# Inner values of five FFN groups turned by VectorE in 32x32 blocks and moved by GpSimd, in place of TensorE transposes

### Which function is being tuned?

```python
h2 = rmsnorm(x, norm2_g[l])
val, gate = jnp.split(h2 @ ffn_up[l], 2, axis=-1)
gate = jax.nn.gelu(causal_dwconv(gate, ffn_dw_w[l], ffn_dw_b[l]), approximate=False)
x = x + (val * gate) @ ffn_down[l]
return rmsnorm(x, final_g)
```

### What was edited?

The five groups of four tiles no longer use TensorE for the transpose. VectorE turns the val rows in square blocks of 32x32 (`val_turn`), which leaves each block transposed but in its old place; GpSimd then carries the blocks to their partitions with sixteen copies of 32 partitions x 128 elements (`val_moves`), each of which waits for the one before. `inner_out` reads the result from SBUF and not from PSUM. The last group, of two tiles, is still transposed by TensorE. In the order of VectorE, `inner_out` comes after two tiles' `down_low`, and `inner_low` after a third; in that of ScalarE, `inner_high` comes after three tiles' `down_high`. The output's two transfers now count on one semaphore.

```diff
@@ -45,7 +45,8 @@
 PTAIL = EXT + max(POOL_WINDOWS) - 1
 HROWS = 32
 HKEYS = S - P
-LATE_PLACED = 2 * (P // HROWS) ** 2
+BLOCKS = P // HROWS
+LATE_PLACED = 2 * BLOCKS ** 2
 HALO_PLACED = 1 + PAIRS * (P // HROWS)
 EPS = 1e-6
 MASK = -float(2 ** 17)
@@ -212,6 +213,8 @@
             down_raw_b = sb(w, "down_raw_b", [P, 2, D])
             val_rows = sb(w, "val_rows", [P, BANK])
             inner = sb(w, "inner", [P, GRP, P])
+            val_turned = sb(w, "val_turned", [P, BANK])
+            valT = sb(w, "valT", [P, GRP, P])
         aT = sb(ctx, "aT", [P, HEADS, TT, EXT])
         with ExitStack() as w:
             w_raw = sb(w, "w_raw", [P, W_RING, D_ATTN])
@@ -226,7 +229,7 @@
             ln_centred ln_folded ln_squared ln_scaled ln_affine swish_done
             rows_used x1_ready x1_added x1g_done x1_squared sum2_set x1_high x1_low sum2_ready var2_ready root2_ready rstd2_ready
             col_ready col_set gate_ready gate_read taps_done gelu_done val_high val_low val_ready val_scaled
-            valT_ready inner_done inner_high inner_low down_high down_low down_done
+            val_turns valT_moved valT_ready inner_done inner_high inner_low down_high down_low down_done
             y_ready fin_squared fin_part fg_halved y_gained fin_root fin_rstd act_step dve_step pool_step""".split()
         s = {n: sem(n) for n in names}
         job_read = [sem(f"job_read{b}") for b in range(2)]
@@ -236,7 +239,7 @@
         dma = {}
         for name, slots in (("vecs", 1), ("consts", 1), ("gains", 1), ("small", 1), ("x", X_SLOTS),
                             ("wk", KT), ("wv", W_SLOTS), ("xn", TT), ("own", OWN_SLOTS), ("wout", KT),
-                            ("gate", TT), ("val", 2), ("down", 4), ("xo", 1), ("fg", 1), ("y", 2)):
+                            ("gate", TT), ("val", 2), ("down", 4), ("xo", 1), ("fg", 1), ("y", 1)):
             dma[name] = [sem(f"{name}_loaded{n}") for n in range(slots)]
 
         def vcol(name, n=0, k=1):
@@ -484,9 +487,8 @@
                         slot = LAST_SLOT + f - LAST
                         load("gate", slot, down_rows(f), io["down_w"][f])
             sp.wait_ge(y_done[1], 1)
-            sp.dma_start(out[:, BANK:], fg[:, BANK:]).then_inc(dma["y"][1], 16)
-            for h in range(2):
-                sp.wait_ge(dma["y"][h], 16)
+            sp.dma_start(out[:, BANK:], fg[:, BANK:]).then_inc(dma["y"][0], 16)
+            sp.wait_ge(dma["y"][0], 32)
 
 
         @block.gpsimd
@@ -573,6 +575,25 @@
                 pool.wait_ge(s["x1_added"], b + 1)
                 tt(x1sq[:, 2 * b:2 * b + 2, 0:EXT], x1T[:, 2 * b:2 * b + 2, :], x1T[:, 2 * b:2 * b + 2, :],
                    ALU.mult).then_inc(s["x1_squared"], 1)
+
+            def val_moves(g):
+                n = len(group_tiles(g))
+                if g > 0:
+                    pool.wait_ge(s["inner_done"], g)
+                else:
+                    pool.wait_ge(s["x1_squared"], KT // 2)
+                pool.wait_ge(s["val_turns"], g + 1)
+                turned = val_turned[:, 0:n * P].rearrange("p (f b r) -> p f b r", b=BLOCKS, r=HROWS)
+                for t in range(BLOCKS):
+                    for b in range(BLOCKS):
+                        at = g * BLOCKS ** 2 + t * BLOCKS + b
+                        if at > 0:
+                            pool.wait_ge(s["valT_moved"], at)
+                        nc.gpsimd.tensor_copy(valT[HROWS * b:HROWS * (b + 1), 0:n, HROWS * t:HROWS * (t + 1)],
+                                              turned[HROWS * t:HROWS * (t + 1), :, b, :]).then_inc(s["valT_moved"], 1)
+
+            for g in range(NG - 1):
+                val_moves(g)
 
 
         @block.tensor
@@ -842,13 +863,10 @@
                                 [w[:, k, 0:n] for w in (val_hi, val_lo)], k == 0, k == KT - 1)
                 ins.then_inc(s["val_ready"], 1)
 
-            def val_transposes(g):
-                pe.wait_ge(s["val_scaled"], g + 1)
-                if g == 0:
-                    pe.wait_ge(s["col_set"], 1)
-                else:
-                    pe.wait_ge(s["inner_done"], g)
-                for n in range(len(group_tiles(g))):
+            def last_val_transposes():
+                pe.wait_ge(s["val_scaled"], NG)
+                pe.wait_ge(s["col_set"], 1)
+                for n in range(len(group_tiles(NG - 1))):
                     ins = nc.tensor.transpose(bank[7][:, n * P:(n + 1) * P], val_rows[:, n * P:(n + 1) * P], ident)
                 ins.then_inc(s["valT_ready"], 1)
 
@@ -873,12 +891,8 @@
             pe.wait_ge(s["rstd2_ready"], 1)
             mm(bank[7][:, 0:1], rstd2[:, HALO:], consts[:, 0, 0:1], start=True, stop=True).then_inc(s["col_ready"], 1)
             for g in range(NG - 1):
-                if g > 0:
-                    val_transposes(g)
                 if g + 1 < NG - 1:
                     gate_pair(2 * g + 2)
-                if g == 0:
-                    val_transposes(0)
                 val(g + 1)
                 if g + 1 < NG - 1:
                     gate_pair(2 * g + 3)
@@ -892,7 +906,7 @@
                     if f == GRP * g and g == NG - 3:
                         gate_pair(2 * NG - 2)
                     if f == GRP * g + 1 and g == NG - 2:
-                        val_transposes(NG - 1)
+                        last_val_transposes()
 
 
             pe.wait_ge(s["inner_low"], NG)
@@ -1099,6 +1113,8 @@
                 act.wait_ge(s["val_ready"], g + 1)
                 if g == 0:
                     act.wait_ge(s["col_set"], 1)
+                else:
+                    act.wait_ge(s["val_turns"], g)
                 A(val_rows[:, 0:n], bank[6][:, 0:n], ACT.Copy, scale=rstd2_col[:]).then_inc(s["val_scaled"], 1)
 
             def inner_high(g):
@@ -1113,12 +1129,10 @@
             val_out(0)
             val_high(1)
             for g in range(NG - 2):
-                if g > 0:
-                    inner_high(g)
-                for f in group_tiles(g):
+                for f in group_tiles(g)[:3]:
                     down_high(f)
-                if g == 0:
-                    inner_high(g)
+                inner_high(g)
+                down_high(GRP * g + 3)
                 gelu(2 * g + 2)
                 val_out(g + 1)
                 val_high(g + 2)
@@ -1371,11 +1385,23 @@
                 tt(inner_lo[:, g % 2, 0:n, :], inner[:, 0:n, :], inner_hi[:, g % 2, 0:n, :].bitcast(F32),
                    ALU.subtract).then_inc(s["inner_low"], 1)
 
+            def val_turn(g):
+                n = group_cols(g)
+                dve.wait_ge(s["val_scaled"], g + 1)
+                if g > 0:
+                    dve.wait_ge(s["valT_moved"], g * BLOCKS ** 2)
+                nc.vector.transpose(val_turned[:, 0:n], val_rows[:, 0:n]).then_inc(s["val_turns"], 1)
+
             def inner_out(g):
                 n = len(group_tiles(g))
-                dve.wait_ge(s["valT_ready"], g + 1)
+                if g < NG - 1:
+                    dve.wait_ge(s["valT_moved"], (g + 1) * BLOCKS ** 2)
+                    src = valT
+                else:
+                    dve.wait_ge(s["valT_ready"], 1)
+                    src = bank[7].rearrange("p (f n) -> p f n", n=P)
                 dve.wait_ge(s["gelu_done"], (GRP * g + n) // 2)
-                tt(inner[:, 0:n, :], bank[7].rearrange("p (f n) -> p f n", n=P)[:, 0:n, :], hidden[:, g % 2, 0:n, :],
+                tt(inner[:, 0:n, :], src[:, 0:n, :], hidden[:, g % 2, 0:n, :],
                    ALU.mult).then_inc(s["inner_done"], 1)
 
             dve.wait_ge(s["rstd2_ready"], 1)
@@ -1383,17 +1409,17 @@
             gate_taps(1)
             dve.wait_ge(s["col_ready"], 1)
             nc.vector.tensor_copy(rstd2_col[:], bank[7][:, 0:1]).then_inc(s["col_set"], 1)
+            val_turn(0)
             val_low(1)
             for g in range(NG - 2):
-                if g > 0:
-                    inner_out(g)
-                    inner_low(g)
-                for f in group_tiles(g):
-                    down_low(f)
-                if g == 0:
-                    inner_out(g)
-                    inner_low(g)
+                down_low(GRP * g)
+                down_low(GRP * g + 1)
+                inner_out(g)
+                down_low(GRP * g + 2)
+                inner_low(g)
+                down_low(GRP * g + 3)
                 gate_taps(2 * g + 2)
+                val_turn(g + 1)
                 val_low(g + 2, (0, 1))
                 gate_taps(2 * g + 3)
                 val_low(g + 2, (2, 3))
```

### Where does the old version spend its time?

How to read it: one execution, slowest core, us unless ns; L and a number is a source line. 1 busy time by engine, 2 the same in 40 slices (tenths; PEclk the granted TensorE clock), 3 DMA queues, 4 the chain that set the end, 5 groups by cost and what they waited for, 6 DMA issues and landing times.

```text
span 265.7 us, 4213 instructions; the slowest of 8 cores (263.7 to 265.7 us)
## 1 busy us (share of the span) xinstructions
PE 258.2 (97%) x1639; PEld 225.3 (85%) x1639; DVE 197.1 (74%) x353; ACT 138.6 (52%) x213; POOL 35.0 (13%) x62
## 2 busy tenths in 40 slices
PE   8999999999999999999999999999999999999991
PEld 8788888899977787877899999989988988999880
DVE  1765443696889999996993659496986896878853
ACT  3765393726016566745710853573565347645732
POOL 1104400448081000031500030000000000000000
PEclk9999999999999999999999999999999999999997
DMA  5999999969401424117999799919999999992002
GB/s 117 325 247 276 298 324 316 330 176 333 154 10 72 158 79 138 47 54 223 301 305 327 281 276 345 316 42 276 315 324 322 313 339 339 331 309 106 2 0 79
DMA packets 19044, 59.30 MB, mean 223 GB/s; under 512 B 2000, under 2 KB 4432, under 8 KB 18384
## 3 DMA queue, kind: packets, MB, share of 16 engines
q1 hardware_dynamic: 18736, 58.75, 69.5%
q10 hardware_dynamic: 288, 0.27, 0.3%
HBM read 58.49 MB, written 0.52 MB: 222 GB/s over the span
## 4 chain that ended last, share of the span: by engine, by line
PE 95%; DMA 2%; ACT 1%; issue 0%; DVE 0%; SPq 0%; DVEq 0%; ACTq 0%
PE psum L585 39%; PE psum L591 17%; PE psum L823 15%; PE psum L655 7%; PE psum L792 6%; PE psum L753 3%; PE psum L687 2%; DMA x_raw<-in_xT 2%; PE psum L712 2%; PE psum L852 1%; PE psum L699 1%; PE psum L733 0%; PE psum L623 0%; PE psum L888 0%; PE psum L690 0%
## 5 line engine op out<-in xcount | busy, mean ns | idle before, releaser
L823 PE MATMUL psum<-x1g,gate_w 128*128 128x130 f32 x352 | 41.3, 275 | 0.0
L823 PEld LDWEIGHTS psum<-x1g,gate_w 128*128 128x128 f32 x352 | 40.6, 191 | 0.4
L1320 DVE TENSOR_TENSOR val_lo<-val_raw,val_hi 128x1024 fp32r<-128x1024 f32 (+1 forms) x24 | 26.0, 1131 | 15.8 <-ACT val_hi L1065 15.8
L585 PE MATMUL psum<-w_hi,x_hi 128*128 128x512 f32 x64 | 26.0, 406 | 0.0
L591 PE MATMUL psum<-x_hi,w_hi 128*128 128x512 f32 x64 | 24.6, 391 | 0.6 <-ACT x_hi L927 0.6
L585 PE MATMUL psum<-w_hi,x_lo 128*128 128x512 f32 x64 | 25.0, 391 | 0.0
L585 PE MATMUL psum<-w_lo,x_hi 128*128 128x512 f32 x64 | 24.9, 390 | 0.0
L591 PE MATMUL psum<-x_lo,w_hi 128*128 128x512 f32 x64 | 24.9, 389 | 0.0
L591 PE MATMUL psum<-x_hi,w_lo 128*128 128x512 f32 x64 | 24.9, 389 | 0.0
L1065 ACT ACTIVATE val_hi<-val_raw 128x1024 fp32r<-128x1024 f32 (+1 forms) x24 | 21.6, 976 | 0.0
L1274 DVE TENSOR_TENSOR_SCAN keep<-keep 128x1024 f32<-128x1024 f32 (+1 forms) x9 | 20.3, 2254 | 1.0 <-ACT keep L984 1.0
(11 more groups left out here) (179 smaller groups left out, 519.0 us busy)
## 6 DMA issues: line engine op xcount, KB each, us to landing
gate_w<-in_gate_w SPq DMA_DIRECT2D x22, 512.0 KB, 10.1
val_raw<-in_val_w SPq DMA_DIRECT2D x5, 2048.0 KB, 14.4
own_w<-in_own_w SPq DMA_DIRECT2D x10, 512.0 KB, 15.2
down_raw_a<-in_down_w SPq DMA_DIRECT2D x10, 512.0 KB, 6.8
down_raw_b<-in_down_w SPq DMA_DIRECT2D x10, 512.0 KB, 7.5
x_raw<-in_xT SPq DMA_DIRECT2D x16, 256.0 KB, 7.7
wk_raw<-in_wk SPq DMA_DIRECT2D x8, 256.0 KB, 7.6
xn_a<-in_xn SPq DMA_DIRECT2D x4, 512.0 KB, 8.2
```

What stands on the lines that cost most here:

```text
L585: ins = mm(dst, lhs[a], rhs[b], start=(first and n == 0), stop=(last and n == 2), **check)
L823: ins = mm(bank[4 + m % 2][:, i * 256:i * 256 + EXT], gate_w[:, (f + i) % TT, k, :], x1g[:, k, :], start=(k == 0 and i == 0), stop=(k == K ...
L1320: tt(val_lo[:, k, 0:n], val_raw[:, g % 2, k, 0:n], val_hi[:, k, 0:n].bitcast(F32), ALU.subtract).then_inc(s["val_low"], 1)
```

### How long did it take before?

| what | value |
|---|---|
| time, median of 3 runs | 267.26 us (267.08 to 267.68) |
| the profiled execution's own time | 267.55 us |
| its span, slowest core | 265.7 us (the eight cores: 263.7 to 265.7) |
| TensorE busy | 258.2 us, 97% of the span |
| VectorE, ScalarE, GpSimd busy | 197.1 (74%), 138.6 (52%), 35.0 us (13%) |
| DMA | 59.30 MB, mean 223 GB/s |
| chain that ended last | TensorE 95%, DMA 2%, ScalarE 1% |

### Did it help?

The kernel now needs 3.6% more time.

| | before | after |
|---|---|---|
| time, median | 267.51 us (267.08 to 268.01, 6 runs) | 277.24 us (276.05 to 278.16, 6 runs) |
| profiled execution's own time | 267.55 us | 276.05 us |
| span, slowest core | 265.7 us | 274.3 us |

The changed kernel is slower: the ratio is 1.0361, 95% interval 1.033 to 1.0391, 9.7 us.

What follows compares the result with a forecast made beforehand. TensorE was taken to bound the FFN without idle; removing five transpose pieces of 0.44 us, with all added work hidden on other engines, gave 267.26 - 2.2 = 265.1 us, range 264.4 to 266.6.

Steps and rivals of the forecast that it cites:

- The gain: TensorE's FFN chain: five pieces of four transposes, 0.44 us each, go away, 2.2 us, with nothing added to TensorE.
- GpSimd's copies were costed as if they ran alone: GpSimd's 32x128 copies: 0.3 to 0.35 us each with the wait, about 5.5 us for sixteen, from 32x28 copies of 0.215 us.
- The spare time: First group, the tightest: copies done by 176.5 us, inner_low by about 180.7, TensorE's down products at about 182.7; some 2 us spare.
- VectorE's own loop gets no longer: VectorE: the turn falls into 2.01 us of idling, the order hides a 0.70 us wait; it already ran ahead of TensorE.
- later groups have more: Groups after the first: more than its some 2 us to spare, since their rows are turned most of a round ahead.
- The prediction's price for the other side: GpSimd copies at 0.7 us delay inner_low about 0.8 us a group, five groups: +1.8 us, 269.1 us; chance of slower 0.08.
- The turn on VectorE: VectorE turns 128x512 once a group: estimated 0.65 us, inside the 2.01 us it idles before val_low for ScalarE's val_high.
- The new order of products and subtractions on VectorE and ScalarE: VectorE's order in the FFN: hides the 0.70 us wait for inner_high behind a down_low.

### Why was the prediction wrong?

The prediction was 265.1 us, 2.2 us faster; the kernel took 277.24 us against 267.51, 9.7 us slower. The main cause is that GpSimd's copies were held beside VectorE's subtractions with two SBUF inputs: eighty copies took 49.3 us, and 23.6 us where that second input came from PSUM.

**The gain was there, and its size fits.** The prediction took five sets of four transposes, 0.44 us each, off a TensorE that bounds the FFN: 2.2 us. With the copies' holding taken away (VectorE's big subtractions reading their second input from PSUM, the copies themselves unchanged) the kernel took 264.85 us against 267.05 of the kernel before, 2.2 us less (1.4 to 2.4 us by the interval of the ratio), and TensorE waited for nothing in the FFN.

**The step that failed: GpSimd's copies were costed as if they ran alone.** The prediction put a copy at 0.3 to 0.35 us and sixteen at 5.5 us, from smaller copies in the profile. Unheld the copies do take that: 0.295 us each, sixteen in 5.5 us, once VectorE's big subtractions had one SBUF input. In the changed kernel the eighty took 49.3 us, mean 0.616 us, and sixteen took 10.8 to 11.2 us in the first four groups and 9.4 us in the fifth, since VectorE fills the same stretch with subtractions that read two operands from SBUF. A copy begun beside one was held to its end, about 1.2 us for 128x1024 and 0.6 us for 128x512, and only one copy went through per such subtraction. This is the main cause of the outcome: moving the second input of these subtractions from SBUF to PSUM, with the copies and the subtractions' length kept, took the time from 277.24 to 264.85 us, and changing nothing but the copies to memsets, which read nothing, took it to 265.12 us. The Trainium skill, page "SBUF — State Buffer", section "SBUF: two separate sides", says that VectorE and GpSimd share a pair of ports as an exclusive lock for a whole instruction, and that a VectorE op with two SBUF inputs takes it only against a GpSimd op that reads SBUF. The traces agree on both sides: 1.18 against 0.30 us for a copy by what VectorE reads, and no memset over 0.286 us beside the same subtractions (0.26 us from start to start). The Trainium skill, page "Perfetto Trace Analysis", section "GPSIMD Engine Instruction", advises to time GpSimd by the spacing of starts and not by reported spans; here both say the same, 1.23 us from start to start for spans of 1.18.

**The spare time was overrated.** For the first group the prediction had the copies done by 176.5 us, the subtractions of the first two down tiles by 178.1, and about 2 us to spare. The subtractions were done at about 178.2 us, as predicted, but the copies ended at 181.6 us; VectorE idled 3.35 us for them, and TensorE waited 1.6 us.

**"VectorE's own loop gets no longer" and "later groups have more" were wrong.** Both took VectorE's lead over TensorE for granted. VectorE can turn a group's val rows only when ScalarE has written them; in ScalarE's order that comes after the gelu, the gelu waits for VectorE's taps, and the taps come after the product of the group before (`inner_out`), which waits for that group's copies. This is a closed loop with the copies in it. On core 4 it was 6.66 us from a product to the next turn, 0.71 us of turn and 11.36 us until the sixteen copies were done and the next product began, 18.73 us in all (products at 200.33, 219.06 and 237.80). VectorE's pitch from one group's product to the next was 17.57 us before, under TensorE's round of 18.53, and 16.67 us with the copies unheld. At 18.73 us TensorE goes at VectorE's pitch. Against the kernel before that costs only 0.2 us a full round, the saved transposes taken off, which hides how late VectorE is getting: its fourth product stood at 227.9 us before and 237.8 after. The bill comes at the end, where TensorE's rounds have no more gate pairs and a smaller val product: there it waited 4.3 us. With the fifth group given back to TensorE the kernel took 273.95 us and this wait was still 2.8 us, so most of it was earlier groups' debt.

**A term was missing: the clock.** After the 4.3 us of idle, TensorE's granted clock was 0.50, which is 1.2 of 2.4 GHz, and twelve matmuls took 5.5 us in place of 2.9. With unused matmuls laid into the idle time the critical products began at the same moment, ran at full clock, and the kernel took 273.37 us. So the clock is 2.7 us of the loss by the two profiled executions, and up to 3.9 of the 9.7 us by the medians; in the difference are three of the changed kernel's six executions, in which two cores had a mean clock of 0.937 in place of 0.986, from a cause that stays open. The prediction's price for the other side (a wait of 0.8 us in each of five groups, 269.1 us) had its first half right, copies of double the time, though without what doubles them; it spread the wait evenly and left the clock out.

**What held.** The turn on VectorE took 0.71 us (0.65 estimated) and fell into VectorE's wait for ScalarE. The new order of products and subtractions on VectorE and ScalarE is not to blame: put alone into the kernel before, it gave 267.72 us against 267.41.

In sum, on core 4 of the two profiled executions: 2.2 us gained on TensorE, 7.0 us of waits for the low part of the product, 2.7 us of lower clock, and, as an estimate, about 1.2 us of matmuls that no longer overlap across those five waits (some 0.24 us each, the distance by which a group otherwise starts before the one ahead has ended); 7.0 + 2.7 + 1.2 - 2.2 = 8.7, with 8.8 us measured between the last matmuls.

### What carries over to other kernels?

Before work is put on GpSimd, look at what VectorE does in the same stretch: beside two-SBUF-input instructions, count one GpSimd instruction that reads SBUF per VectorE instruction, not GpSimd's own duration; many small copies then pay for many VectorE instructions. Fewer and larger copies were not tried here. Check a moved step against the shortest round of the loop, not the usual one, and ask whether it closes a loop with the engine that it is to relieve; add the cost of the clock where the estimate lets TensorE go idle: it fell after 4.3 us of idle time here, and after 2.8 us with the fifth group given back to TensorE. If the second input can come from PSUM, the holding is gone, as the run with 264.85 us shows; its bank held zeros, so that the low parts came out as the full values, and a real use has to have the operand there.

### What did the hardware show beyond the expected?

A 32x128 copy on GpSimd takes 0.30 us beside an idle VectorE or one whose second input is in PSUM, and 1.18 us beside a 128x1024 subtraction of two SBUF operands, while a GpSimd memset of the same piece has a mean of 0.20 us and never took over 0.286 beside those subtractions. The holding goes the other way too, only weaker: a VectorE set of four tap instructions took 1.34 us beside copies and 1.13 us without, and on core 4 the mean of the 128x1024 val subtractions in the FFN rose from 1.22 to 1.27 us.
